# Mixing rows of x by the linear-attention scores before the value weights, with attention values first and a table of weight buffers

### What is the reference?

```python
hn = rms_norm(h, norm_mix[i])
proj = hn @ w_in[i]
gq, gk, gv, glr, gog, aq, ak, av = jnp.split(proj, SPLIT_POINTS, axis=-1)
...
a = jnp.einsum('bhnid,bhnjd->bhnij', q * jnp.exp(cum - mid), k * jnp.exp(mid - cum))
o_intra = jnp.einsum('bhnij,bhnje->bhnie', jnp.where(causal, a, 0.0), v)
...
o = o_intra + o_inter
o = o * lax.rsqrt(jnp.mean(o * o, axis=-1, keepdims=True) + RMS_EPS) * head_norm.astype(f32)
return (o * jax.nn.silu(out_gate.astype(f32))).astype(out_gate.dtype)
...
h = h + jnp.concatenate([o_gla, o_att], axis=-1) @ w_out[i]
h = h + peer_ffn(rms_norm(h, norm_ffn[i]), peer_wq[i], peer_subkeys[i], peer_u[i], peer_v[i])
gate = jax.nn.sigmoid(rms_norm(h, norm_ple[i]) @ w_ple_gate[i])
h = h + (p[i] @ w_ple[i]) * gate
```

### Which lines change?

The GLA values are no longer made. In their place TensorE multiplies the rows of x (as loaded, without norm or gain) by the scores, in f32: for each of 8 blocks of 128 features, 4 multiplications of 256 columns (4 heads x 64 tokens). ScalarE and VectorE move each block to SBUF with the norm's gain. Then 4 multiplications of 64 columns a block, f32, take the unsplit units 6 and 7. The factor 1/rms of each row moves into the keys, which are scaled by its square. x (2 MB) is loaded a second time for this. The attention values now stand where the GLA values stood, two of their row tiles ahead of the scores and two behind. The product of probabilities and values is in two banks, and the output projection begins with its attention half. The rings of weight buffers are replaced by a table of places, and SyncE's waits are written out one by one. In the cut below, the functions that stand behind a plus sign are new.

```diff
-RAW, SPLIT = 4, 3
...
+SLOTS = 12
+SPLITS = (U_AV, 1, 3, 5, U_AV + 1, 8, 9, 12, 13, 15, 16, 14, 17, *range(U_GATE, N_UNITS))
+RAWS = {0: (U_AV, LAST), 1: (1, 8, 14, 20), 2: (3, 9, 15, 21), 3: (5, 13, 17, 23), 10: (U_AV + 1, 12, 16, 22), 11: (U_GV, 19),
+        "row": (U_GV + 1, 18), "keys": (26,), "mixed0": (24,), "mixed1": (25,)}
+PLACE = {n: place for place, units in RAWS.items() for n in units}
+
+PAIRED = {1: (4, 7), 3: (5, 8), 5: (6, 9), U_AV + 1: (4, 7), 8: (5, 8), 9: (6, 9), 12: (4, 7), 13: (5, 8), 15: (6, 9),
+          24: (4, 7), 25: (5, 8), 26: (6, 9), LAST: (1, 2)}
...
+    VA = at("att_values", [P, NT, ATT_W], w_at)
+    XR = [at(f"x_rows{t}", [P, D], w_at + 8 * KB * (10 + t // 2) + t % 2 * 4 * KB) for t in range(NT)]
+    XA = [at(f"x_rows_again{t}", [P, D], (a + 40 * KB, b)[t // 2] + t % 2 * 4 * KB) for t in range(NT)]
...
-    early = ["gk0", "gk1", "ak0", "ak1", "ak2", "ak3", "rb", ("gv", 0, 0), "glr", "gq", ("gv", 0, 1), "z0", "z1", "aq0", "gq_t",
-             ("gv", 0, 2), "aq1", "aq0_t", "aq1_t", ("gv", 0, 3)] + \
-        [("gv", 1, t) for t in range(NT)] + ["gla_s0", "gla_s1"] + [("score", h) for h in range(HP)] + ["og0", "og1", "gla_o", ("av", 0, 0), "og_t"] + \
-        [("av", 0, 1), "gla_ssq", ("av", 0, 2), ("av", 0, 3)] + [("p_t", h) for h in range(HP)] + \
-        [("av", 1, t) for t in range(NT)] + ["pv"]
+    early = ["gk0", "gk1", "ak0", "ak1", "ak2", "ak3", "rb", ("av", 0, 0), "glr", "gq", ("av", 0, 1), "z0", "z1", "aq0", "gq_t",
+             ("av", 0, 2), "aq1", "aq0_t", "aq1_t", ("av", 0, 3), ("av", 1, 0), ("av", 1, 1), "gla_s0", "gla_s1"] + \
+        [("score", h) for h in range(HP)] + [("av", 1, 2), ("av", 1, 3), "gla_o", "og0", "og1", ("ax", 0), "og_t"] + \
+        [("ax", d) for d in range(1, 4)] + [None] + [("ax", d) for d in range(4, ND)] + [("p_t", h) for h in range(3)] + \
+        [None, ("p_t", 3), "pv0", "pv1", "gla_ssq"]
     ps.plan(early, len(bank))
 
-    late = ["wo0", "wo1", "wo0_t", "wo2", "wo1_t", "wo3", "wo2_t", ("wq", 0, 0), ("wq", 0, 1), "wo3_t",
...
+            sp.wait_ge(s_ssq, NT)
+            unit(U_AV + 1)
+            unit(U_GV)
             sp.wait_ge(*ps.is_full("glr"))
             sp.wait_ge(s_xo, ND)
             sp.dma_start(BIAS[:, :, FAR:SEQ], ins["bias_near"]).then_inc(s_bias, 16)
-            for n in range(8, U_AV):
-                unit(n)
+            sp.wait_ge(*low_done(1))
+            unit(8)
+            sp.wait_ge(*low_done(3))
+            unit(9)
+            sp.wait_ge(*low_done(5))
+            unit(13)
+            sp.wait_ge(*low_done(U_AV + 1))
+            unit(12)
+            sp.wait_ge(*ps.is_full(("av", 0, NT - 1)))
+            unit(U_GV + 1)
             sp.wait_ge(s_chain_d, 6)
             for k in range(KE):
                 sp.dma_start(w_emb[k][:], ins["w_ple"][:, k * D:(k + 1) * D]).then_inc(s_emb, 16)
-            for n in range(U_AV, U_OUT):
-                unit(n)
+            sp.wait_ge(*ps.is_full(("score", HP - 1)))
+            for t in range(NT):
+                sp.dma_start(XA[t][:], ins["x"][t * P:(t + 1) * P, :]).then_inc(s_xa[t], 16)
+            sp.wait_ge(*low_done(8))
+            unit(14)
+            sp.wait_ge(*low_done(9))
...
+            unit(15)
...
+            sp.wait_ge(*low_done(12))
+            unit(16)
+            sp.wait_ge(*low_done(13))
+            unit(17)
+            sp.wait_ge(*low_done(15))
+            unit(21)
+            sp.wait_ge(*ps.is_full("gla_o"))
+            unit(18)
+            unit(19)
+            sp.wait_ge(*low_done(14))
+            unit(20)
+            sp.wait_ge(*low_done(16))
+            unit(22)
+            sp.wait_ge(*low_done(17))
+            unit(23)
+            sp.wait_ge(*ps.is_full("pv1"))
+            unit(LAST)
+            unit(26)
+            sp.wait_ge(*ps.is_full("wo3"))
+            sp.wait_ge(s_x2l, 4)
+            unit(24)
+            sp.wait_ge(s_xi_moved, 1)
+            sp.wait_ge(*ps.is_full(("q_t", 0, 1)))
+            unit(25)
...
-            rows(("gv", 0, 0), U_GV, 0)
+            rows(("av", 0, 0), U_AV, 0)
...
+            for t in range(2, NT):
+                rows(("av", 1, t), U_AV + 1, t)
             halves("og0", U_OG, X2)
             halves("og1", U_OG + 1, X2)
...
+            def mix_x(d):
+                if d == 0:
+                    for m in range(NP):
+                        pe.wait_ge(*ps.was_read(f"gla_s{m}"))
+                    for t in range(NT):
+                        pe.wait_ge(s_xa[t], 16)
+                pe.wait_ge(*ps.is_free(("ax", d)))
                 for t in range(NT):
-                    pe.wait_ge(*ps.was_read(("gv", k, t)))
-            pe.wait_ge(*ps.is_free("gla_o"))
-            for h in range(GLA_HEADS):
-                for t in range(NT):
-                    last = mm(ps.at("gla_o")[:, h * CHUNK:(h + 1) * CHUNK], VG[:, t, h * GLA_DV:(h + 1) * GLA_DV],
-                              AT[:, h, t * CHUNK:(t + 1) * CHUNK], start=(t == 0), stop=(t == NT - 1))
-            last.then_inc(*ps.made("gla_o"))
-            rows(("av", 0, 0), U_AV, 0)
+                    last = mm(ps.at(("ax", d))[:, 0:UC], XA[t][:, d * P:(d + 1) * P], AT[:, :, t * CHUNK:(t + 1) * CHUNK],
+                              start=(t == 0), stop=(t == NT - 1))
+                last.then_inc(*ps.made(("ax", d)))
+
+            def mixed_values(d):
+                if d == 0:
+                    for k in range(2):
+                        pe.wait_ge(*raw_ready(U_GV + k))
+                    pe.wait_ge(*ps.is_free("gla_o"))
+                pe.wait_ge(*ps.was_read(("ax", d)))
+                for h in range(GLA_HEADS):
+                    last = mm(ps.at("gla_o")[:, h * CHUNK:(h + 1) * CHUNK],
+                              raw[U_GV + h // 2][:, d, h % 2 * GLA_DV:(h % 2 + 1) * GLA_DV], AXG[:, d, h, :],
+                              start=(d == h == 0), stop=(d == ND - 1 and h == GLA_HEADS - 1))
+                if d == ND - 1:
+                    last.then_inc(*ps.made("gla_o"))
+
+            mix_x(0)
             fold_t("og_t", 3)
             fold_t("og_t", 4, part0=2, free=False).then_inc(*ps.made("og_t"))
-            rows(("av", 0, 1), U_AV, 1)
-
-            pe.wait_ge(s_sq, 1)
-            pe.wait_ge(*ps.is_free("gla_ssq"))
-            mm(ps.at("gla_ssq")[:, 0:UC], ones[:, 0:P], SQ[:], start=True, stop=True).then_inc(*ps.made("gla_ssq"))
-            rows(("av", 0, 2), U_AV, 2)
-            rows(("av", 0, 3), U_AV, 3)
+            mix_x(1)
+            for d in range(2, ND):
+                mix_x(d)
+                mixed_values(d - 2)
+            mixed_values(ND - 2)
             for h in range(HP):
                 pe.wait_ge(s_pn, h + 1)
                 pe.wait_ge(*ps.is_free(("p_t", h)))
                 for t in range(NT):
                     last = nc.tensor.transpose(ps.at(("p_t", h))[:, tok[t]], S[:, h, tok[t]], ident[:])
                 last.then_inc(*ps.made(("p_t", h)))
-            for t in range(NT):
-                rows(("av", 1, t), U_AV + 1, t)
-
-            pe.wait_ge(*ps.is_free("pv"))
+                if h == 0:
+                    mixed_values(ND - 1)
+
             for h in range(HP):
                 if h % 2 == 0:
+                    pe.wait_ge(*ps.is_free(f"pv{h // 2}"))
                     for t in range(NT):
                         pe.wait_ge(*ps.was_read(("av", h // 2, t)))
                 pe.wait_ge(*ps.was_read(("p_t", h)))
                 for t in range(NT):
-                    last = mm(ps.at("pv")[:, h * P:(h + 1) * P], VA[:, t, h * P:(h + 1) * P], PT[:, h, tok[t]],
+                    last = mm(ps.at(f"pv{h // 2}")[:, h % 2 * P:(h % 2 + 1) * P], VA[:, t, h * P:(h + 1) * P], PT[:, h, tok[t]],
                               start=(t == 0), stop=(t == NT - 1))
-            last.then_inc(*ps.made("pv"))
-
-
+                if h % 2:
+                    last.then_inc(*ps.made(f"pv{h // 2}"))
+            pe.wait_ge(s_sq, 1)
+            pe.wait_ge(*ps.is_free("gla_ssq"))
+            mm(ps.at("gla_ssq")[:, 0:UC], ones[:, 0:P], SQ[:], start=True, stop=True).then_inc(*ps.made("gla_ssq"))
 
             def add_t(k):
...
+            for k in range(2):
+                pe.wait_ge(*ps.was_read(f"pv{k}"))
+                for u in range(4):
+                    halves(f"wo{u}", U_OUT + u, M2, range(GLA_HEADS + 2 * k, GLA_HEADS + 2 * k + 2), opens=(k == 0), ends=False)
             pe.wait_ge(s_m2, 1)
-            halves("wo0", U_OUT, M2, 0, GLA_HEADS)
-            halves("wo1", U_OUT + 1, M2, 0, GLA_HEADS)
-            halves("wo2", U_OUT + 2, M2, 0, GLA_HEADS // 2)
-            pe.wait_ge(s_m2, 2)
-            pe.wait_ge(*ps.was_read("pv"))
-            halves("wo0", U_OUT, M2, GLA_HEADS)
-            halves("wo1", U_OUT + 1, M2, GLA_HEADS)
+            for u in range(2):
+                halves(f"wo{u}", U_OUT + u, M2, range(GLA_HEADS), opens=False)
             add_t(0)
-            halves("wo2", U_OUT + 2, M2, GLA_HEADS // 2)
```

(78 more changed lines are left out.)

269 lines of the change are left out of this document (111 added, 158 removed).

### Where does the old version spend its time?

One profiled execution on the slowest core, in us unless ns is written; L12 is line 12 of the kernel. 1 busy time (PEld: TensorE's weight loads), 2 busy tenths in 40 slices (PEclk: granted clock), 3 DMA queues, 4 the chain that ended last, 5 costly groups with the idle time before them and its releaser, 6 DMA issues.

```text
span 371.8 us, 4564 instructions; the slowest of 8 cores (367.8 to 371.8 us)
## 1 busy us (share of the span) xinstructions
PE 307.2 (83%) x1568; PEld 212.6 (57%) x1568; DVE 248.5 (67%) x685; ACT 127.9 (34%) x243; POOL 98.4 (26%) x104
## 2 busy tenths in 40 slices
PE   4999999999899989997768895777974676666795
PEld 2888899998899988852223562223631222222284
DVE  0774189899557656666885548875778866886515
ACT  3684178636562724211030010322002213340163
POOL 3320009300000002433243323353233342234004
PEclk9899999999899999999698999899999999999997
DMA  7999716542999978999999999999999999999400
GB/s 185 306 355 326 241 47 226 150 193 73 297 314 329 361 290 301 294 324 346 345 342 322 344 343 346 340 325 341 340 340 329 334 345 347 343 339 299 194 0 30
DMA packets 17542, 104.52 MB, mean 281 GB/s; under 512 B 2416, under 2 KB 3568, under 8 KB 6384
## 3 DMA queue, kind: packets, MB, share of 16 engines
q0 software_dynamic: 9504, 67.11, 53.2%
q1 hardware_dynamic: 8016, 37.12, 30.3%
HBM read 103.96 MB, written 0.26 MB: 280 GB/s over the span
## 4 chain that ended last, share of the span: by engine, by line
PE 37%; DMA 29%; DVE 23%; ACT 5%; issue 4%; DVEq 0%; SPq 0%; ACTq 0%; POOLq 0%
DMA expert_row<-uv,expert 28%; PE bank L601 9%; DVE expert_row L1424 6%; PE bank L815 5%; PE bank L573 3%; PE bank L561 3%; PE bank L574 2%; PE bank L563 2%; PE bank L562 2%; DVE w_low L1099 2%; DVE diag L1429 2%; PE bank L767 2%; DMA gains_t<-gains_t 2%; DVE hit L1402 2%; PE bank L584 2%
## 5 line engine op out<-in xcount | busy, mean ns | idle before, releaser
L815 PE MATMUL bank<-expert_row,diag 128*128 128x512 f32 x256 | 128.8, 634 | 50.3 <-DVE diag L1429 49.3
L815 PEld LDWEIGHTS bank<-expert_row,diag 128*128 128x128 f32 x256 | 45.6, 196 | 124.8 <-issue 123.4
L522 POOL DMA_INDIRECT expert_row<-uv,expert x62 | 68.2, 1099 | 132.3 <-PE bank L815 113.8
L1424 DVE SCALAR_TENSOR_TENSOR expert_row<-expert_row,xf 128x1024 f32<-128x1024 f32 x64 | 78.2, 1222 | 29.7 <-DMA expert_row<-uv,expert 29.4
L1045 ACT ACTIVATE gelu<-acts 128x1 f32<-128x1 f32 x64 | 13.0, 203 | 152.7 <-DVE expert_row L1424 152.6
L1429 DVE TENSOR_SCALAR diag<-dup,gelu,gate 128x128 f32<-128x128 f32 x64 | 26.5, 415 | 26.7 <-ACT gelu L1045 26.3
L561 PE MATMUL bank<-w_high,xg_t_high 128*128 128x256 f32 x96 | 28.4, 295 | 2.1 <-DVE w_low L1099 2.1
L1099 DVE TENSOR_TENSOR w_low<-w_raw,w_high 128x2048 fp32r<-128x2048 f32 x11 | 25.4, 2319 | 6.3 <-ACT w_high L877 6.3
L562 PE MATMUL bank<-w_low,xg_t_high 128*128 128x256 f32 x96 | 27.8, 290 | 0.0
L563 PE MATMUL bank<-w_high,xg_t_low 128*128 128x256 f32 x96 | 27.8, 290 | 0.0
L877 ACT ACTIVATE w_high<-w_raw 128x2048 fp32r<-128x2048 f32 x11 | 20.8, 1907 | 6.7 <-DMA w_raw<-weights 4.2
(11 more groups left out here) (255 smaller groups left out, 542.0 us busy)
## 6 DMA issues: line engine op xcount, KB each, us to landing
w_raw<-weights SPq DMA_DIRECT2D x18, 1024.0 KB, 12.0
x_t_first_weights<-first SPq DMA_DIRECT2D x8, 640.0 KB, 12.6
x_rows<-x SPq DMA_DIRECT2D x4, 512.0 KB, 18.4
w_raw_mixed<-weights SPq DMA_DIRECT2D x2, 1024.0 KB, 6.4
w_ple<-w_ple SPq DMA_DIRECT2D x2, 512.0 KB, 5.8
keys_t<-keys_t SPq DMA_DIRECT2D x1, 1024.0 KB, 6.5
w_raw_row<-weights SPq DMA_DIRECT2D x1, 1024.0 KB, 15.2
w_raw_part<-weights SPq DMA_DIRECT2D x2, 512.0 KB, 12.6
```

The source lines that it names most:

```text
L522: nc.gpsimd.indirect_dma_start(row[j % RING][:], None, ins["uv"], bass.IndirectOffsetOnAxis(ap=expert[:, j:j + 1], axis=0)).then_inc(s_row ...
L815: last = mm(acc[half][:], diag[j % DIAGS][:], row[j % RING][:, D + half * SEQ:D + (half + 1) * SEQ], start=False, stop=(j == PAIRS - 1))
L1424: V_.scalar_tensor_tensor(out=u, in0=u, scalar=1.0, in1=XF[:], op0=ALU.mult, op1=ALU.mult, accum_out=acts[:, j:j + 1]).then_inc(s_dot, 1)
```

### How fast was the old version?

| what | before |
|---|---|
| time, median of 3 runs | 376.96 us (376.69 to 377.67) |
| the profiled execution: its own time, and its span | 373.52 us, 371.8 us |
| busy share PE, DVE, ACT, POOL | 83%, 67%, 34%, 26% |
| moved by DMA | 104.52 MB, mean 281 GB/s |
| of it the gather (q0), the loads (q1) | 67.11 MB, 37.12 MB |
| GB/s in slices 1 to 16 of 40 (9.3 us each) | 185 306 355 326 241 47 226 150 193 73 297 314 329 361 290 301 |
| PE busy in tenths, slices 1 to 20 | 49999999998999899977 |
| TensorE waits on another engine, 76 to 165 us | 2.1 us on the low part of unit 10, 1.1 us on ScalarE |

### What happened to the run time?

Change in run time: -0.69%.

The changed kernel takes 374.3 us (median of 11 runs, 373.12 to 376.37) beside 376.81 us of the kernel before (11 runs): ratio 0.9931, 95% interval 0.9911 to 0.995, so 2.5 us less by the medians and 2.6 us by the ratio. On another chip the same kernel had the ratio 0.9899 (0.9872 to 0.9926).

A forecast was written before the change was run, and what follows sets the result against it. TensorE was taken to bound the kernel until the first gather, DMA bytes afterwards. A 7.2 us saving, less about 1.5 and 0.7 us given back, left 5 us with x's second load absorbed: 372.0 us, range 367.5 to 377.5 us.

The forecast's parts named there:

- the second load of x: Ahead of the gather: 2.1 MB more to load, 6.2 us at 337 GB/s, expected to be absorbed by idle DMA time.
- forecast 5 us: Up to the first gather: TensorE's 7.2 us saving, less about 1.5 us and about 0.7 us given back.
- Two stages were to set the end: Whole kernel: TensorE nearly always busy until the first gather at 145.22 us, then expert rows moving at 337 GB/s.
- What TensorE saves: Ahead of the first gather: 5.2 us net of work, with the vanished wait 7.2 us.
- 26.5 us of work were to go: On TensorE: eight row tiles of linear-attention values, 23.0 us, and their f32 product with the scores, 3.52 us, removed.
- 21.3 us to come: On TensorE: 32 f32 multiplications of 256 columns, 14.3 us, and 32 of 64 columns, 7.0 us, added.
- a wait of 2 us to vanish: TensorE's wait inside the 84 to 97 us stage, about 2 us, gone because the mixing needs no split weights.
- What was to be given back ahead of the gather: Against TensorE's 7.2 us: about 1.5 us of head norm chain and about 0.7 us of waiting ahead of the scores.
- the head norm's chain: Behind the attention product, covered only by the output projection's attention half: about 1.5 us left open.
- a wait ahead of the attention scores: TensorE waits there for VectorE, with two value tiles fewer ahead; about 0.7 us given back.
- The strongest way to a slower time: Late loads held by SyncE's order and 2.1 MB extra run into the gather; with a longer norm chain, 379 us; slower 0.12.

### Why was the prediction right in its outcome and wrong about the second load of x?

The change made the kernel faster, 374.3 us beside 376.81 us (ratio 0.9931, interval 0.9911 to 0.995). I had predicted 372.0 us, in a range of 367.5 to 377.5 us: the side was right, the time inside the range, the gain about half of the forecast 5 us.

Main cause of the measured outcome: TensorE has less to do ahead of the gather of expert rows, which brings its first issue forward by 5.8 us in the mean of the cores (6.5 us in a second profile, from another chip). A part of that is given back in the gather stage, which ends by bytes, because SyncE issues the weight loads in one fixed order with a wait of 10.4 us in it: 2.1 MB of loads, not 0.64 MB, are still to be moved when the gather begins, and they push 1.04 MB of expert rows back, worth 3.1 us of the 5.8 us. That leaves 2.7 us, beside 2.6 us measured.

The part of the order is shown by reordering three loads alone. With 0.9 MB left at the first gather the changed kernel took 367.45 us, ratio to the kernel before 0.9838 (0.9814 to 0.9861); with two of its loads issued later and 2.5 MB left it took 372.72 us on the same chip, ratio 0.9991 (0.997 to 1.0013). The gather began at the same point within 0.2 us in the two. As it stands, with 1.9 to 2.1 MB left, the changed kernel had 0.9899 and 0.9931 on two other chips.

Point by point. The first gather is timed from the product that spreads 1/rms, about 42 us from the start. There are six buffers for expert rows, so the seventh gather is the first that has to wait until a row has been added.

- Two stages were to set the end, TensorE's up to the first gather and the DMA engines' from there: right. In seven profiled kernels the seventh gather stands 17.34 us behind the first (17.39 us in the eighth), and from there rows move at 325 to 331 GB/s to the end.
- What TensorE saves: 26.5 us of work were to go and 21.3 us to come, and a wait of 2 us to vanish, 7.2 us in all. The mixing of x measured 8 x 1.78 = 14.2 us and the value weights 8 x 0.84 = 6.7 us, together 21.0 us, so the sizes of the work were right. The wait was mis-sized. It lasted 2.1 us, and behind it TensorE was granted the lower clock for a while (0.97 of full speed over 44 to 110 us on all eight cores), where cores of the changed kernel that did not wait had 1.00. What that costs can be read from the wait for x, in the changed kernel and the variants of it that load all of x again. Of the cores that waited 2.0 to 2.1 us, three kept the full clock and reached the first gather 95.6 to 96.1 us after 1/rms was spread; five fell to 0.87 in the stage of 84 to 97 us and reached it after 97.3 to 97.7 us. So the vanished wait was worth about 1.2 to 2.1 us more than its length; that is an estimate carried over from these cores.
- What was to be given back ahead of the gather: 2.2 us, for the head norm's chain (1.5 us open) and a wait ahead of the attention scores (0.7 us). The chain left 0.5 us open, and the wait was 0.9 us on most cores and up to 1.3 us, so this term was too large by 0.8 us. On a core that didn't wait for x the sum is then 5.5 + 2.1 - 0.5 - 0.9 = 6.2 us, and 7.4 to 8.3 us with the clock's part. Measured were 7.4 us: 94.2 us to the first gather, where it had been 101.6 us. The net forecast of 5 us up to there was too low, by an effect of the clock that it did not have; that the mean of all cores, 5.8 us, came near it owes something to luck, as waits for x took away a part.
- The second load of x was to be absorbed, since the DMA engines had idle time early and the new table takes units earlier: this step failed. The early stretches were used: from 47 to 93 us the slowest core moved 241 GB/s in the mean of five slices, where the slowest core before had moved 138 GB/s. But then SyncE waited, and on every core there were 3 us in which the engines moved nothing (106 to 109 us on one of them). (The 148 GB/s from 84 to 97 us, on which the forecast relied, were those of one core; the eight moved 124 to 331 GB/s in that stretch.) The 1.46 MB more of loads left 1.04 MB more of expert rows behind the seventh gather, 3.1 us at the 337 GB/s of the forecast.
- The strongest way to a slower time was that SyncE's fixed order would hold late loads behind waits, until they and the second x run into the gather and cost 6.2 us. The mechanism came true, the cost by half. And it isn't the bytes of x as such: with half of the second x left out, 1.98 MB of loads were still left and the stage from the seventh gather was no shorter (192.7 against 192.1 us). The order decides.
- The slowest core. I reasoned about one core, but the metric is the slowest of eight. On the chip of the second timing, the mean core gained 4.5 us (369.1 to 364.7) and the slowest 3.6 us (371.4 to 367.8). Cores that are late from the start gain less: those that spread 1/rms by 41.6 us reached the gather 94.2 us later, the others, at 43.1 to 45.0 us, 95.1 to 98.4 us later (first profile of the changed kernel). The cause is their wait of 1.5 to 2.8 us for x and, on three of them, the lower clock behind it: with half of the second x left out no core waited, and all eight reached the gather 94.2 to 94.6 us later. But even then the spans lay between 361.8 and 368.2 us, and the time fell by only 0.6 us.

What stays open: between the first two profiles the stage from the seventh gather grew by 5.0 us, and the rows left account for 3.1 us of it. The rest is a rate of 325.5 against 328.6 GB/s, with one profile of each, and those two are probably of different chips; on the faster chips the changed kernel ran at 330 GB/s and the stage grew by 1.8 us, for 0.88 MB more of rows left. That the chip explains the rest is likely and not shown. Between the cores the spread of the spans grew from 4.0 to 8.5 us in these profiles; it stands already at the first gather, where it was 4.8 us before and 9.4 us after. Why the spans still spread by 6.4 us with half of the second x left out, when the first gathers lay only 5.2 us apart, is not settled.

### What carries over to other kernels?

When a stage that ends by bytes follows one that ends by an engine, an earlier start is worth only as much as the other transfers are out of the way: count the megabytes left at the hand-over, not the average DMA load ahead of it. One issuing engine with waits in a fixed order is a queue in which a load that is free to go stands behind one that isn't; order it by when the buffers come free, and look for stretches of no traffic ahead of a full one. A wait of TensorE that a change adds or removes can be worth more than its length: look at the granted clock behind it. And where the metric is the slowest core, read the gain core by core.

### What did the runs show of the hardware that was not expected?

- Loads and gather share the engines nearly by halves when both have work: on core 0 of the kernel with two units later, 47.4% and 51.4% of the 16 engines went to them in 17 us, and the gather's rows came in with 2.72 MB instead of 4.44 MB.
- For a short stretch one core moved 410 to 426 GB/s (112 to 121 us, right behind the gap), while in the gather stage, with all eight cores at it, none averaged more than 341 GB/s over 163 to 345 us in any of the eight profiled kernels.
- A quarter of the columns only halves the cost of an f32 multiplication: four of 64 columns, with four loads of 128x128 weights, took 0.84 us, and four of 256 columns 1.78 us.
- A wait of TensorE of 2.0 to 2.1 us came with a granted clock of 0.87 from 84 to 97 us on five cores and of 1.00 on three, with the same instructions. The cores with the lower clock reached the first gather 1.2 to 2.1 us later.
